# One sum in DRAM instead of two for the expert blocks of a mixture-of-experts layer

### What does this kernel compute?

```python
def swiglu(x, w1, w3, w2):
    return (jax.nn.silu(x @ w1) * (x @ w3)) @ w2

# routed_experts: tokens sorted by expert, cut into blocks of 128 rows
def run_block(args):
    xb, e = args
    return swiglu(xb, w_e1[e], w_e3[e], w_e2[e])
yd = lax.map(run_block, (xd.reshape(n_blocks, EXPERT_BLOCK, d), blk_e)).reshape(n_rows, d)
return jax.ops.segment_sum(yd * wd[:, None], td, num_segments=t)

# moe_ffn and trunk_layer
routed + swiglu(h, lw['w_s1'], lw['w_s3'], lw['w_s2'])
x = x + g2 * moe_ffn(h)
```

### Which lines change?

There is one sum, `sums`. Every block scatters into it, and each scatter waits until the one before it has landed, where before it waited for the last but one. ScalarE still waits, before it writes a `yb` buffer, for the scatter that read that buffer two blocks earlier. The zero stores of `sums1`, its load at the end and the additions of the two sums go away.

```diff
-        sp.wait_ge(s_zero, 1)
-        for t in range(NT):
-            sp.dma_start(S["sums1"][t * P:(t + 1) * P, :], xg[1]).then_inc(s_acc0, 16)
...
+        sp.wait_ge(s_hp, 16 * NT)
         sp.wait_ge(s_tsc, 16 * NT * TOPK)
...
             nb = sp.value_load(nblk[0:1, 0:1], min_val=NE, max_val=NBLK)
-            sp.wait_ge(se["l13"], 2 * nb)
-            for b, count in enumerate(((nb + 1) // 2, nb // 2)):
-                sp.wait_ge(s_sc[b], count * 16)
-                for t in range(NT):
-                    sp.dma_start(yt[b][t], sums[b][t * P:(t + 1) * P, :]).then_inc(s_yt[b][t], 16)
+            sp.wait_ge(s_sc, nb * 16)
+            for t in range(NT):
+                sp.dma_start(yt[t], S["sums"][t * P:(t + 1) * P, :]).then_inc(s_yt[t], 16)
...
                 def scatter():
                     m, b = n - 3, (u - 3) % 2
                     v = entry(pool, ID, m, 0, NID - 1)
-                    if not (first and m < 2):
-                        pool.wait_ge(s_sc[b], 32 * i + 16 * ((u - 3) // 2))
+                    if not (first and m < 1):
+                        pool.wait_ge(s_sc, 16 * RING * i + 16 * (u - 3))
                         hold(pool, 1)
                     pool.tensor_copy(si[b][:, :], wslot(tabs, v, 0)).then_inc(se["si"], 1)
                     pool.wait_ge(se["si"], m + 1)
                     pool.wait_ge(se["ye"], m + 1)
                     hold(pool)
 
-                    pool.indirect_dma_start(out=sums[b], out_offset=bass.IndirectOffsetOnAxis(ap=si[b][:, 0:1], axis=0),
+                    pool.indirect_dma_start(out=S["sums"], out_offset=bass.IndirectOffsetOnAxis(ap=si[b][:, 0:1], axis=0),
                                             in_=yb[b], in_offset=None, compute_op=ALU.add,
-                                            bounds_check=TOK - 1, oob_is_err=False).then_inc(s_sc[b], 16)
+                                            bounds_check=TOK - 1, oob_is_err=False).then_inc(s_sc, 16)
...
                     if not (isinstance(n, int) and m < 2):
-                        act.wait_ge(s_sc[u % 2], 32 * i + 16 * ((u - 2) // 2))
+                        act.wait_ge(s_sc, 16 * RING * i + 16 * (u - 3))
...
-            for t in range(2):
-                dve.wait_ge(s_yt[0][t], 16)
-                dve.tensor_tensor(yt[0][t], yt[0][t], g2b[:, min(t, 1), :], ALU.mult).then_inc(s_cb, 1)
...
+            for t in range(NT):
+                dve.wait_ge(s_yt[t], 16)
+                dve.tensor_tensor(yt[t], yt[t], g2b[:, min(t, 1), :], ALU.mult).then_inc(s_cb, 1)
+                dve.wait_ge(s_cb, t + 1)
+                dve.tensor_tensor(yt[t], yt[t], x1[:, t, :], ALU.add).then_inc(s_cc, 1)
```

More of the change, by code:

```diff
@@ L1994, in build @@
     s_ove = sem("s_ove")
-    s_acc0 = sem("s_acc0")
-    s_sc = [sem(f"s_sc{b}") for b in range(2)]
+    s_sc = sem("s_sc")
     pX, pH, pG, pY = psum[:, 0:1024], bank(2), bank(3), psum[:, 2048:3072]
-    sums = [S["sums"], S["sums1"]]
     slot_table = S["slots"].rearrange("(r a n) w -> a r n w", a=16, n=NID)
-    yt = [[mem.at(M_R + 5120 * b + 1024 * t, D) for t in range(NT)] for b in range(2)]
-    s_yt = [[sem(f"s_yt{b}{t}") for t in range(NT)] for b in range(2)]
+    yt = [mem.at(M_R + 1024 * t, D) for t in range(NT)]
+    s_yt = [sem(f"s_yt{t}") for t in range(NT)]
     s_cb = sem("s_cb")
@@ L2115, in shared_gpsimd @@
         pool.wait_ge(s_hp, 16 * NT)
+        pool.wait_ge(s_zero, 1)
         pool.wait_ge(se["z"], 1)
-        pool.wait_ge(s_acc0, 16 * NT)
         for n in range(2):
@@ L2397, in _ @@
                 dst = O["yp"][0] if t == 0 else O["ys"][0, (t - 1) * P:t * P, :]
-                act.dma_start(dst, yt[0][t]).then_inc(s_fin, 16)
+                act.dma_start(dst, yt[t]).then_inc(s_fin, 16)
             act.wait_ge(s_fin, 16 * NT)
@@ L2522 @@
         "sums": nc.dram_tensor("sums", [TOK, D], F32, kind="Internal").ap(),
-        "sums1": nc.dram_tensor("sums1", [TOK, D], F32, kind="Internal").ap(),
     }
```

### What does the profiler show before the change?

How to read it: one execution, slowest core, us unless ns; L and a number is a source line. 1 busy time by engine, 2 the same in 40 slices (tenths; PEclk the granted TensorE clock), 3 DMA queues, 4 the chain that set the end, 5 groups by cost and what they waited for, 6 DMA issues and landing times.

```text
span 1666.7 us, 25487 instructions
## 1 busy us (share of the span) xinstructions
PE 1529.4 (92%) x7703; PEld 1167.4 (70%) x7704; DVE 1021.7 (61%) x1613; ACT 732.6 (44%) x1083; POOL 690.4 (41%) x741
## 2 busy tenths in 40 slices
PE   7799788889989999989988999999999999999991
PEld 2688687778889999974444666666666666666660
DVE  2866688656667557544764666666666556655554
ACT  2523344333443232211214666666666656655550
POOL 1645276322214333410362455544546445444440
PEclk9999899989999999999999999999999999999996
DMA  9320100000016556436156879999999999999975
GB/s 330 108 101 3 38 1 1 1 1 1 1 27 178 152 150 227 135 113 219 39 226 229 318 250 337 310 357 336 343 332 350 338 341 330 345 331 332 336 241 202
DMA packets 126850, 333.71 MB, mean 200 GB/s; under 512 B 21156, under 2 KB 76584, under 8 KB 102056
## 3 DMA queue, kind: packets, MB, share of 16 engines
q1 hardware_dynamic: 104552, 288.09, 46.9%
q0 software_dynamic: 21440, 42.04, 10.3%
q10 hardware_dynamic: 784, 2.65, 0.4%
HBM read 316.54 MB, written 47.95 MB: 219 GB/s over the span
## 4 chain that ended last, share of the span: by engine, by line
DMA 28%; PE 21%; DVE 2%; SPq 1%; issue 1%; ACT 1%; ACTq 0%; DVEq 0%; POOL 0%; POOLq 0%
DMA mem<-in_w_e 27%; PE psum L2315 5%; PE psum L1834 4%; PE psum L2296 2%; PE psum L2298 2%; PE psum L2297 2%; PE psum L1696 2%; SPq L2222 1%; PE psum L2304 1%; PE psum L2054 1%; DMA sums<-mem,si 1%; PE psum L1855 0%; DVE e_wlo L2410 0%; ACT e_whi L2010 0%; DMA mem<-sums 0%
## 5 line engine op out<-in xcount | busy, mean ns | idle before, releaser
L2410 DVE TENSOR_TENSOR e_wlo<-mem,e_whi 128x2048 fp32r<-128x2048 f32 x140 | 314.6, 2289 | 176.4 <-ACT e_whi L2010 176.3
L2010 ACT ACTIVATE e_whi<-mem 128x2048 fp32r (+1 forms) x140 | 260.7, 1909 | 107.1 <-SPq L2215 89.9
L2252 POOL TENSOR_TENSOR held<-nhalf 1x1 f32<-1x1 f32 x206 | 144.3, 701 | 294.1 <-ACT mem_h L2370 146.2
L2315 PE MATMUL psum<-mem 128*128 x560 | 253.5, 595 | 10.8 <-ACT mem L2378 10.5
L2296 PE MATMUL psum<-e_whi,e_xhi 128*128 128x512 f32 x560 | 228.1, 407 | 2.9 <-DVE e_xlo L2418 2.9
L2298 PE MATMUL psum<-e_wlo,e_xhi 128*128 128x512 f32 x560 | 222.1, 397 | 0.0
L2297 PE MATMUL psum<-e_whi,e_xlo 128*128 128x512 f32 x560 | 222.0, 396 | 0.0
L2315 PEld LDWEIGHTS psum<-mem 128*128 128x128 f32 x560 | 100.9, 190 | 114.9 <-issue 114.7
L1570 POOL TENSOR_TENSOR w_lo<-mem,w_hi 128x1024 fp32r<-128x1024 f32 x30 | 87.3, 2931 | 139.6 <-ACT w_hi L1507 139.6
L2296 PEld LDWEIGHTS psum<-e_whi,e_xhi 128*128 128x128 f32 x560 | 105.7, 189 | 25.7 <-issue 2.4
L2298 PEld LDWEIGHTS psum<-e_wlo,e_xhi 128*128 128x128 f32 x560 | 105.5, 188 | 25.6
(11 more groups left out here) (334 smaller groups left out, 3331.2 us busy)
## 6 DMA issues: line engine op xcount, KB each, us to landing
mem<-in_w_e SPq DMA_DIRECT2D x192, 1024.0 KB, 10.6
mem<-in_w_mod SPq DMA_DIRECT2D x24, 1024.0 KB, 10.9
mem<-in_w_in SPq DMA_DIRECT2D x16, 512.0 KB, 4.4
sums<-mem SPq DMA_DIRECT2D x10, 512.0 KB, 5.4
mem<-sums SPq DMA_DIRECT2D x10, 512.0 KB, 7.7
mem<-in_x_sample SPq DMA_DIRECT2D x8, 512.0 KB, 12.1
mem<-in_w_in SPq DMA_DIRECT2D x2, 2048.0 KB, 8.1
mem<-in_w_oa SPq DMA_DIRECT2D x8, 512.0 KB, 5.5
```

The source lines that it names most:

```text
L2010: act.activation(wHi13[b][:, a].rearrange("p k n -> p (k n)"), raw, ACT.Copy).then_inc(se["h13"], 1)
L2252: pool.tensor_tensor(held[:, c:c + 1], nhalf[0:1, 0:1], nhalf[0:1, 0:1], ALU.add)
L2315: mm = pe.matmul(pY[:, c * 512:(c + 1) * 512], gT[:, f, :], rows_.rearrange("p o w -> p (o w)"), start=(f == 0), stop=(f == 1))
L2410: dve.tensor_tensor(wLo13[b][:, a].rearrange("p k n -> p (k n)"), raw, wHi13[b][:, a].rearrange("p k n -> p (k n)").bitcast(F32), ALU.subt ...
```

### How fast was the old version?

| | before |
|---|---|
| time, median of 3 runs (lowest, highest) | 1670.98 us (1670.85, 1672.49) |
| the profiled execution's own time | 1668.47 us |
| its span in the profile | 1666.7 us |
| its mean granted TensorE clock | 0.976 |
| busy: TensorE / VectorE / ScalarE / GpSimd | 92% / 61% / 44% / 41% |
| first and last scatter of an expert block start at | 929.5 and 1633.7 us |
| DMA busy share, 930 to 1070 us / 1070 to 1230 / 1300 to 1600 | 0.90 / 0.95 / 0.93 |
| TensorE busy in the same stretches | 100% / 100% / 97% |
| median gather of a block, from issue to landing | 11.0 us |

### Faster or slower?

Slower: a run takes 4.7% more time than it did.

| | before | after |
|---|---|---|
| time, median (lowest, highest) | 1670.91 us (1670.04, 1672.49), 4 runs | 1748.66 us (1738.09, 1759.11), 4 runs |
| the profiled execution's own time | 1668.47 us | 1749.92 us |
| its span in the profile | 1666.7 us | 1748.2 us |
| up to the first scatter | 929.5 us | 929.4 us |
| first to last scatter, 69 intervals | 704.2 us, 10.2 each | 793.7 us, 11.5 each |

The kernel is slower: the ratio is 1.0474, with a 95% interval of 1.045 to 1.0499. The three stretches account for the two spans: -0.1 + 89.5 - 7.9 = +81.5 us, and 1748.2 - 1666.7 is 81.5 us. All of the loss is in the block loop.

The account below looks back on a forecast made before the run. TensorE and weight transfers, both nearly full, were taken to bound the loop before, the scatter chain after. 1671 us plus 87 for the loop minus 9 gave about 1749 us; predicted 1748 us, range 1700 to 1800.

Parts of the forecast that it names:

- The loop was not bound by scatters before, and is after: Block loop: TensorE and weight transfers nearly full at about 10.2 us; chained scatters would make it 11.3 to 11.8 us.
- The length of a landing: Block loop, scatter start to data landed: median 10.6 us while weights stream, shrinking to 9 to 9.5 us.
- The work between landing and next scatter: GpSimd in the block loop: short hold and index copy 0.3 us, second hold 1.75, then 0.16; about 2.3 us.
- The sum: Whole kernel: 1671 + 87 - 9, about 1749 us; the loop adds 75 to 105 us over 67 intervals.
- The gathers and the buffers would have slack: Block loop: gathers, issued ahead, have slack in a longer period; so do yb buffers, their wait unchanged; no cost given.
- The end: After the loop: last scatter about 6 us instead of 8.8, saving 3; three fewer VectorE operations save 3.6 us.
- The zero stores: Ahead of the loop: dropping 2.6 MB of zero stores saves 3 us at most.
- The way to the other side: Block loop: landing shrinks nearly to 6 us, chain hides inside 10.2 us, about 1663 us; chance of faster 0.05.

### Why was the prediction right?

The main cause of the measured outcome: each scatter waits for the one before it to land, so an expert block takes one landing (mean 9.6 us while weights stream) plus GpSimd's work between two scatters (mean 2.0 us), 11.5 us in place of 10.2 us. With that wait alone put into the kernel before, two sums and all, it took 1751.05 us, against 1748.66 us with the whole change and 1670.91 us before.

**The loop was not bound by scatters before, and is after.** The prediction read from GpSimd's idle time, which always ended with ScalarE, that the scatter had slack, and said that the chain would take its place. That held: in the changed kernel 67 waits of GpSimd, 377 us in all, end with a landing, and in the stretch 1070 to 1300 us TensorE went from 229.74 us busy of 230 to 210.72.

**The length of a landing.** It was said to shrink from a median of 10.6 us to 9 to 9.5 us, as the slower loop relieves the DMA engines. The median over all scatters shrank less, from 10.4 to 10.0 us, with the DMA share down from about 0.94 to 0.88. What adds up over a chain is the mean, and that was 9.6 us, so the number that was used came nearly true, in part by luck. That the bytes of the weights stretch a landing was shown by loading an eighth of them: with the chain the mean fell from 9.6 to 5.9 us, and the kernel then took 1648.9 us, no more than the 1655.8 us of the kernel before with the same light weights (one run each). How much of the small shrinkage from 10.4 to 10.0 us is due to the lower share is open: before, 34 of the 69 later scatters started while their predecessor was still on its way, and in the chain none did. No run tells the two apart.

**The work between landing and next scatter.** It was put at 2.3 us, most of it a hold of 1.75 us taken for fixed work ahead of each scatter. The size was about right, the reason was wrong. That hold takes 0.18 us when it is undisturbed and the median of the whole part is 1.1 us; the mean is 2.0 us because in some links GpSimd is stopped by an operation of VectorE (below). The two errors, landing too short and work too long, cancelled, which is luck: 11.3 to 11.8 us per block was forecast, 11.5 us measured.

**The sum.** 75 to 105 us were forecast for the loop, over 67 intervals, and 87 went into the sum; the loop has 69 intervals and grew by 89.5 us. That the forecast of 1748 us lies within a microsecond of the measured 1748.66 is luck too: the four runs lie 21 us apart.

**The gathers and the buffers would have slack.** Partly right. TensorE did wait 62.4 us for gathered rows, in 28 waits, and ScalarE 120 us (74.3 + 45.8, 40 waits) for landings before it wrote a block. Neither is on the path: only one scatter waited for its data.

**The end.** 6.6 us were forecast from a faster last scatter and three VectorE operations less; 7.9 us came. The scatter gave 2.7 (8.79 to 6.11 us, with no loads of a first sum beside it), the part after the load 3.8, and the load itself 1.4 (5.21 to 3.77 us), which was not forecast.

**The zero stores.** Up to 3 us were allowed for them; they were worth 0.1, as the first scatter started at 929.4 instead of 929.5 us.

**The way to the other side** was that landings shrink until the chain hides. The runs show that this way exists but was not taken here: with light weights it hides, and with a scatter that stores without adding (mean landing 8.6 us) the kernel took 1651.9 us, about 1% less than the kernel before. The margin was about 1.3 us per block.

That the wait is needed with one sum is what the Trainium skill states, in DMA: Bandwidth & Descriptors, section Rules for kernel authors: an accumulating DMA reads its destination and writes it later, so another write in between is lost, and one has to wait for the earlier DMA's semaphore. No run here shows adds to the same rows in flight together.

### What carries over to other kernels?

Before a wait is tightened from "the last but one" to "the last", compare the landing time plus the issuing engine's work after it with the loop's period: here 9.6 + 2.0 us stood against 10.2 us, and 1.3 us per block over 69 intervals outweighed 7.9 us saved once at the end. Here the second destination bought one whole period of slack for the price of an extra pass at the end. Take a landing under the load of the loop: the same scatter took a median of 6.1 us with light weights and 10.4 us with the full stream. Adding instead of storing cost about another microsecond under the full stream (10.0 against 8.9 us), half of it in the issue on GpSimd (1.60 against 1.04 us).

### What did the runs show of the hardware?

**VectorE stops GpSimd.** A hold on one element, usually 0.18 us, took 2.13 us, and the issue of a scatter, usually 1.6 us, took 3.47 us. VectorE and GpSimd in the timeline of the changed kernel:

```profile
1305.12 4.49 DVE L2402 TENSOR_TENSOR e_wlo<-mem,e_whi 128x2048 fp32r<-128x2048 f32 x2 [1.55 <-ACT e_whi L2008]
```

```profile
1304.94 0.18 POOL L2244 TENSOR_TENSOR held<-nhalf 1x1 f32<-1x1 f32 x1 [3.89 <-DMA sums<-mem_h,si]
1305.08 0.18 POOL L2268 COPY si<-mem 128x1 int32 x1
1305.33 2.13 POOL L2244 TENSOR_TENSOR held<-nhalf 1x1 f32<-1x1 f32 x1
```

The first of the two VectorE operations (2.29 us each) ends at 1305.12 + 2.29 = 1307.41 us, the hold at 1307.46. The second ends at 1309.61; the scatter's issue that began at 1307.62 ends at 1311.09, about 1.5 us after it. The 1.75 us hold of the kernel before is the same thing: it ends at 1326.31 us, and the VectorE row beside it says

```profile
1321.77 4.50 DVE L2410 TENSOR_TENSOR e_wlo<-mem,e_whi 128x2048 fp32r<-128x2048 f32 x2 [2.54 <-ACT e_whi L2010]
```

whose end is 1326.27 us. It is the rule and not a chance: in the block loop all 37 holds of over 0.5 us in the changed kernel, and 66 of the 68 before, end 0.04 to 0.05 us behind an operation of that line of VectorE, and none of the short holds lies inside one. The Trainium skill, SBUF — State Buffer, section SBUF: two separate sides, states that a VectorE operation with two SBUF inputs and a GpSimd operation that reads SBUF take an exclusive lock on a shared port pair, and the later one waits for the whole operation. The traces agree in the times above; no run took the VectorE operation away. Before the change this was hidden in GpSimd's slack; in a chain it is paid.

**Time saved ahead of a scatter came back partly in its landing.** With the index copy moved ahead of the wait, GpSimd's part of a link fell by 1.0 us and the landing grew by 0.7 us. Part of the reason may be that the issue itself got longer, a mean of 1.83 us against 1.76 for the changed kernel. Another part may be that the quicker loop loads the DMA engines more, at a share of 0.91 against 0.88 from 1300 to 1600 us. No run tells them apart.

**The times of the changed kernel scatter more.** The lowest and highest of 4 runs lay 21 us apart in the changed kernel (1738.09 to 1759.11) and 2.5 us in the kernel before. Of the other chained kernels with full weights, the one with two sums spread over 14.6 us, the one that stores without adding over 10.6 and the one with the index copy moved ahead over only 5.1. Where a landing is in the path, its variation is too; that this is the cause was not tested.
